# A transformer layer pair on one core: two output products as seven-product pairs, three special steps in the input pairs, five rounded places and three raw units

### Which function is being tuned?

```python
proj = jnp.einsum('bsd,dn->bsn', rms_norm(x, norm_g), w_in)         # input product, many column groups
y_a  = jnp.einsum('bsc,cd->bsd', sigmoid(o_a) * h_a * silu(z_a), w_a)
y_b  = jnp.einsum('bsc,cd->bsd', o_b * silu(z_b), w_b)
y    = sigmoid(g_a) * y_a + sigmoid(g_b) * y_b
x    = x + jnp.einsum('bsd,de->bse', y, w_out)                      # first output product
u    = _rmsnorm(x, norm_mix_g);  p = jnp.einsum('bsd,de->bse', u, w_in_2)
y    = concatenate([fourier_mix(p), dilated_attention(p)])
h    = x + jnp.einsum('bse,ed->bsd', y, w_out_2)                    # second output product
a    = jnp.square(relu(jnp.einsum('bsd,df->bsf', _rmsnorm(h, norm_mlp_g), w_up)))
out  = _rmsnorm(h + jnp.einsum('bsf,fd->bsd', a, w_down), norm_final_g)
```

### What was edited?

- The middle two chunks of both output products become one pair each, with special steps 2, 3 and 5 (new `pair_mid` and `projection_mid` on each engine). Token sums are made in the first chunk, from groups 1, 4 and 6.
- The first five input pairs have special steps 2, 3 and 5 instead of 2 and 5 (first pair) or 3 and 5 (the others); the other three stay at 2 and 5.
- The ring of raw units goes from four to three, that of rounded places from four to five (six to seven in the MLP); the last four pieces keep places of their own.
- Up to the MLP, the sums of a unit's weight blocks are made behind that unit's own first and second piece, no longer behind the first piece of the unit before it; a raw unit is then free after its third piece. In the MLP they are made behind the second piece of the unit before.

```diff
-RING = 4
+RAW = 3
+RING = 5
+END = 4
+PAIRS_MID = 2
+SUM_AT_MID = (2, 3, 5)
+ORDER_MID = (0, 2, 1, 4, 3, 6, 5, 7)
-GROUPS_IN = (1, 4)
-SUM_AT_IN = [(2, 5)] + [(3, 5)] * 4 + [(2, 5)] * 3
+GROUPS_IN = (1, 4, 6)
+SUM_AT_IN = [(2, 3, 5)] * 5 + [(2, 5)] * 3
-        raw = place("raw", [P, RING, 2 * PIECE], f32, 0)
-        w_hi = place("w_hi", [P, RING, PIECE], f32r, 32)
-        w_lo = place("w_lo", [P, RING, PIECE], f32r, 48)
+        raw = place("raw", [P, RAW, 2 * PIECE], f32, 0)
+        w_hi = place("w_hi", [P, RING, PIECE], f32r, 24)
+        w_lo = place("w_lo", [P, RING, PIECE], f32r, 44)
...
-            sp.dma_start(raw[:, 3, :], stream[3]).then_inc(raw_landed[3], 16)
-            sp.dma_start(nat[:, 0, :], x_v[:, 0, :]).then_inc(x_ready[0], 16)
-            for u in range(RING, UNITS):
-                sp.wait_ge(w_rest, FIRST_PIECE[u - RING] + 2)
-                sp.dma_start(raw[:, u % RING, :], stream[u]).then_inc(raw_landed[u % RING], 16)
-                if u == RING:
+            for u in range(RAW, UNITS):
+                sp.wait_ge(w_rest, FIRST_PIECE[u - RAW] + (3 if u - RAW in SUM_UNITS_IN else 2))
+                sp.dma_start(raw[:, u % RAW, :], stream[u]).then_inc(raw_landed[u % RAW], 16)
+                if u == RAW:
+                    sp.dma_start(nat[:, 0, :], x_v[:, 0, :]).then_inc(x_ready[0], 16)
+                if u == RAW + 1:
                     sp.dma_start(nat[:, 1, :], x_v[:, 1, :]).then_inc(x_ready[1], 16)
...
+            def pair_mid(m):                                        # TensorE
+                whole, mixed = parts_in
+                pe.wait_ge(t_by_dve, by_dve.at())
+                for step in range(STEPS):
+                    kt = 2 * ORDER_MID[step]
+                    if step == SUM_AT_MID[0]:
+                        pe.wait_ge(proj_read, chunk.at() * 2)
+                    if step in SUM_AT_MID:
+                        i = SUM_AT_MID.index(step)
+                        sum_step(kt, whole, mixed, a_hi, a_lo, xs_mid_his[i], xs_mid_los[i], len(GROUPS_IN) * (m + 1) + i + 1,
+                                 i == 0, i == len(SUM_AT_MID) - 1)
+                    elif step == STEPS - 1:
+                        end_step(kt, whole, a_hi, a_lo)
+                    else:
+                        plain_step(kt, whole, a_hi, a_lo, first=step == 0)
+                chunk.add(2)
+
+            def projection_mid(m, head, before, tail):
+                def slot(j):
+                    if j == 1:
+                        pe.wait_ge(part_read, 5 * (PAIRS_IN + m) + 5)
+                    tail(j)
+                project(a_hi, a_lo, slot=head, before=before)
+                pair_mid(m)
+                project(a_hi, a_lo, slot=slot, free=(part_read, 5 * (PAIRS_IN + m) + 1))
...
-            projection(y_head, y_before, r_tail)
+            projection_mid(0, y_head, y_before, r_tail)
...
-            projection(mix_slot, mix_before, m_tail)
+            projection_mid(1, mix_slot, mix_before, m_tail)
...
-                    if u + 1 in SUM_UNITS and piece.n == FIRST_PIECE[u]:
-                        sum_weights(u + 1)
+                    if u in SUM_UNITS_IN and piece.n == FIRST_PIECE[u]:
+                        first_sums(u)
+                    if u in SUM_UNITS_IN and piece.n == FIRST_PIECE[u] + 1:
+                        other_sums(u)
+                    if u + 1 in SUM_UNITS and u >= UNITS_MLP and piece.n == FIRST_PIECE[u] + 1:
+                        first_sums(u + 1)
+                        other_sums(u + 1)
...
+            def pair_mid(m):                                        # VectorE
+                for step in range(STEPS):
+                    def slot(j):
+                        if step == SUM_AT_MID[-1] + 1:
+                            join_mixed_mid(m, j)
+                    if step == STEPS - 1:
+                        join_whole_mid(m)
+                    pieces(4 if step in SUM_AT_MID else 2, slot=slot)
+                chunk.add(2)
...
+            def projection_mid(m, head, g, other):
+                def first_slot(j):
+                    head(j)
+                    if 5 <= j:
+                        rest_of_x_mid(m, j - 5)
+                    if 4 <= j <= 6:
+                        sum_x_mid(m, j - 4)
+                pieces(slot=first_slot)
+                if m == 0:
+                    dve.wait_ge(x_again, 16)
+                add_chunk(0, other)
+                pair_mid(m)
+                def last_slot(j):
+                    if j < 2:
+                        add_joined(j, other)
+                    turn_tail(j, g)
+                pieces(slot=last_slot)
+                add_chunk(3, other)
```

More of the change, by code:

```diff
@@ L34 @@
 UNITS_MLP = UNITS - N_SLABS * 32
+PAIRS_MID = 2
+FIRST_MID = (1 + 4 * 30 + 14 + 4 * 8 + 4, UNITS_MLP - 12)
+SUM_AT_MID = (2, 3, 5)
+ORDER_MID = (0, 2, 1, 4, 3, 6, 5, 7)
 UNITS_IN = 1 + 4 * 6
 PAIRS_IN = 8
-GROUPS_IN = (1, 4)
-SUM_AT_IN = [(2, 5)] + [(3, 5)] * 4 + [(2, 5)] * 3
-ORDER_IN = [(0, 2, 1, 3, 5, 4, 6, 7) if at[0] == 2 else (0, 2, 3, 1, 5, 4, 6, 7) for at in SUM_AT_IN]
+PAIRS_PRE = PAIRS_IN + PAIRS_MID
+GROUPS_IN = (1, 4, 6)
+SUM_AT_IN = [(2, 3, 5)] * 5 + [(2, 5)] * 3
+ORDER_IN = [(0, 2, 1, 3, 5, 4, 6, 7) if len(at) == 2 else (0, 2, 1, 4, 3, 6, 5, 7) for at in SUM_AT_IN]
 def _sum_units():
     units = [UNITS_IN + STEPS * p + i for p in range(PAIRS_IN) for i in SUM_AT_IN[p]]
+    units += [first + i for first in FIRST_MID for i in SUM_AT_MID]
     first = [UNITS_MLP + 32 * (q // 2) + 16 + STEPS * (q % 2) for q in range(PAIRS)]
@@ L51 @@
 SUM_UNITS = _sum_units()
-SUMS_IN = 2 * PAIRS_IN
+SUM_UNITS_IN = [u for u in SUM_UNITS if u < UNITS_MLP]
+SUMS_IN = sum(len(at) for at in SUM_AT_IN)
+SUMS_PRE = SUMS_IN + len(SUM_AT_MID) * PAIRS_MID
+SUMS_VO = sum(len(at) for at in SUM_AT_IN[:5])
 def _pieces():
@@ L76, in place_of @@
         return piece % RING
-    if piece >= PIECES - RING:
-        return piece % RING + RING_DEEP
+    if piece >= PIECES - END:
+        return piece - (PIECES - END) + RING_DEEP
     n = (piece - DEEP) % RING_DEEP
@@ L204, in build @@
         xs_lo = place("xs_lo", [P, 2, 4, P], f32r, 148.25)
+        xs_hi_3 = place("xs_hi_3", [P, 4, P], f32r, 176.25)
+        xs_lo_3 = place("xs_lo_3", [P, 4, P], f32r, 178.25)
+        xs_his = [xs_hi[:, 0], xs_hi[:, 1], xs_hi_3]
+        xs_los = [xs_lo[:, 0], xs_lo[:, 1], xs_lo_3]
         joined = place("joined", [P, 4, CW], f32, 152.25)
@@ L231, in build @@
         y2 = place("y2", [P, TT, H_2 * HD_2], f32, 136)
+        xs_mid = place("xs_mid", [P, 4, P], f32, 126)
+        joined_mid = place("joined_mid", [P, 4, CW], f32, 128)
+        xs_mid_hi = place("xs_mid_hi", [P, 2, 4, P], f32r, 136)
+        xs_mid_lo = place("xs_mid_lo", [P, 2, 4, P], f32r, 140)
         q2_t = place("q2_t", [P, H_2, TOK], f32, 144.25)
@@ L238, in build @@
         m_lo = place("m_lo", [P, KT, TOK], f32r, 128)
-        w_hi_end = place("w_hi_end", [P, RING, PIECE], f32r, 64)
-        w_lo_end = place("w_lo_end", [P, RING, PIECE], f32r, 80)
+        w_hi_end = place("w_hi_end", [P, END, PIECE], f32r, 64)
+        w_lo_end = place("w_lo_end", [P, END, PIECE], f32r, 80)
         w_hi_deep = place("w_hi_deep", [P, 2, PIECE], f32r, 144.25)
@@ L249, in build @@
         hi_places = [w_hi[:, i, :] for i in range(RING)] + [w_hi_deep[:, i, :] for i in range(2)]
-        hi_places += [w_hi_end[:, i, :] for i in range(RING)]
+        hi_places += [w_hi_end[:, i, :] for i in range(END)]
         lo_places = [w_lo[:, i, :] for i in range(RING)] + [w_lo_deep[:, i, :] for i in range(2)]
-        lo_places += [w_lo_end[:, i, :] for i in range(RING)]
+        lo_places += [w_lo_end[:, i, :] for i in range(END)]
         e_at = 180.25
@@ L269, in build @@
         stg2 = place("stg2", [P, TT, CW], f32, at + 4)
+        xs_mid_hi_3 = place("xs_mid_hi_3", [P, 4, P], f32r, at)
+        xs_mid_lo_3 = place("xs_mid_lo_3", [P, 4, P], f32r, at + 2)
+        xs_mid_his = [xs_mid_hi[:, 0], xs_mid_hi[:, 1], xs_mid_hi_3]
+        xs_mid_los = [xs_mid_lo[:, 0], xs_mid_lo[:, 1], xs_mid_lo_3]
         at += 8
@@ L341, in w_sums @@
         def w_sums(i):
-            if i < 2 * 5:
+            if i < SUMS_VO:
                 return w_sum_vo[:, i % 2, :]
-            return (w_sum_z if i < SUMS_IN else w_sum)[:, i % 2, :]
+            return (w_sum_z if i < SUMS_IN else w_sum_vo if i < SUMS_PRE else w_sum)[:, i % 2, :]
         def par_c(name, i=0):
@@ L359, in build @@
         early_x = sem("early_x")
-        raw_landed = [sem(f"raw_landed{i}") for i in range(RING)]
+        raw_landed = [sem(f"raw_landed{i}") for i in range(RAW)]
         w_rounded = sem("w_rounded")
@@ L1153, in pair @@
                 if q:
-                    pe.wait_ge(part_read, 5 * (PAIRS_IN + q - 1) + 1)
+                    pe.wait_ge(part_read, 5 * (PAIRS_PRE + q - 1) + 1)
                 else:
@@ L1174, in _ @@
             sums = Tally()
-            sums.add(len(GROUPS_IN))
+            sums.add(len(GROUPS_IN) * (1 + PAIRS_MID))
```

(135 more changed lines are left out.)

20 lines of the change are left out of this document (10 added, 10 removed).

### What does the profiler show before the change?

How to read it: one execution, slowest core, us unless ns; L and a number is a source line. 1 busy time by engine, 2 the same in 40 slices (tenths; PEclk the granted TensorE clock), 3 DMA queues, 4 the chain that set the end, 5 groups by cost and what they waited for, 6 DMA issues and landing times.

```text
span 2093.8 us, 25113 instructions
## 1 busy us (share of the span) xinstructions
PE 2079.1 (99%) x10018; PEld 1745.8 (83%) x10018; DVE 1465.3 (70%) x1911; ACT 1124.3 (54%) x1471; POOL 69.4 (3%) x85
## 2 busy tenths in 40 slices
PE   9999999999999999999999999999999999999998
PEld 7888888888888888888888888888888888888886
DVE  6877888886555786556554455566896896797794
ACT  6555555555544675554454454354564565465463
POOL 0000000000000020000000000000010000000000
PEclk9999999999999999999999999999999999999999
DMA  8545455565466534465755542455476477567564
GB/s 334 184 179 206 176 207 215 184 237 202 168 225 201 190 142 161 141 226 197 300 185 185 190 161 101 161 201 183 180 239 231 163 236 239 180 218 255 183 211 134
DMA packets 62196, 413.88 MB, mean 198 GB/s; under 512 B 7040, under 2 KB 7680, under 8 KB 14720
## 3 DMA queue, kind: packets, MB, share of 16 engines
q1 hardware_dynamic: 53856, 382.71, 50.9%
q0 software_dynamic: 7648, 28.84, 4.9%
q10 hardware_dynamic: 576, 0.73, 0.1%
HBM read 394.69 MB, written 8.39 MB: 193 GB/s over the span
## 4 chain that ended last, share of the span: by engine, by line
PE 96%; DVE 1%; ACT 1%; issue 1%; DMA 0%; SPq 0%; POOLq 0%; POOL 0%; DVEq 0%; ACTq 0%
PE proj L661 15%; PE proj L663 15%; PE proj L662 14%; PE proj L1117 11%; PE proj L1121 6%; PE proj L760 5%; PE proj L762 5%; PE proj L761 5%; PE tbank L762 2%; PE tbank L760 2%; PE tbank L761 2%; PE tbank L616 2%; PE bank_a L760 1%; PE bank_a L762 1%; PE bank_a L761 1%; PE bank_b L760 1%
## 5 line engine op out<-in xcount | busy, mean ns | idle before, releaser
L1837 DVE TENSOR_TENSOR w_lo<-raw,w_hi 128x1024 fp32r<-128x1024 f32 (+1 forms) x627 | 738.6, 1193 | 484.8 <-ACT w_hi L1226 477.8
L1226 ACT ACTIVATE w_hi<-raw 128x1024 fp32r<-128x1024 f32 (+1 forms) x627 | 640.7, 1034 | 695.9 <-PE proj L663 439.9
L661 PE MATMUL proj<-w_hi,a_both 128*128 128x512 f32 x1216 | 487.2, 401 | 1.7 <-DVE a_both L1924 1.7
L663 PE MATMUL proj<-w_hi,a_both 128*128 128x512 f32 x1216 | 474.9, 391 | 0.0
L662 PE MATMUL proj<-w_lo,a_both 128*128 128x512 f32 x1216 | 473.6, 389 | 0.0
L663 PEld LDWEIGHTS proj<-w_hi,a_both 128*128 128x128 f32 x1216 | 228.2, 188 | 49.3
L661 PEld LDWEIGHTS proj<-w_hi,a_both 128*128 128x128 f32 x1216 | 228.6, 188 | 46.9 <-DVE a_both L1924 2.5
L662 PEld LDWEIGHTS proj<-w_lo,a_both 128*128 128x128 f32 x1216 | 228.7, 188 | 44.9
L1117 PE MATMUL proj<-a_both,w_hi 128*128 128x512 f32 x672 | 160.6, 391 | 0.3 <-DVE a_both L1883 0.3
L1117 PEld LDWEIGHTS proj<-a_both,w_hi 128*128 128x128 f32 x672 | 123.6, 188 | 24.4 <-DVE a_both L1883 0.5
L1837 DVE TENSOR_TENSOR w_lo_deep<-raw,w_hi_deep 128x1024 fp32r<-128x1024 f32 x86 | 98.3, 1164 | 45.9 <-ACT w_hi_deep L1226 45.8
(11 more groups left out here) (531 smaller groups left out, 3160.6 us busy)
## 6 DMA issues: line engine op xcount, KB each, us to landing
raw<-stream SPq DMA_DIRECT2D x358, 1024.0 KB, 4.8
nat<-stg POOLq DMA_DIRECT2D x35, 256.0 KB, 8.4
nat<-x SPq DMA_DIRECT2D x2, 1024.0 KB, 16.8
z_store<-z POOLq DMA_DIRECT2D x1, 2048.0 KB, 7.8
ga_store<-z POOLq DMA_DIRECT2D x1, 2048.0 KB, 12.3
gb_store<-z POOLq DMA_DIRECT2D x4, 512.0 KB, 7.1
yb<-z_store POOLq DMA_DIRECT2D x4, 512.0 KB, 9.4
ga<-ga_store POOLq DMA_DIRECT2D x1, 2048.0 KB, 8.1
```

What stands on the lines that cost most here:

```text
L661: nc.tensor.matmul(banks[t][:, :], ah, wh, start=first, stop=False)
L663: last = nc.tensor.matmul(banks[t][:, :], al, wh, start=False, stop=end)
L1226: A(hi_places[s][:, 0:width], src, ACT.Copy).then_inc(w_rounded, 1)
L1837: V.tensor_tensor(lo_places[s][:, 0:width], src, hi_places[s][:, 0:width].bitcast(f32), SUB).then_inc(w_rest, 1)
```

### What were the times without the change?

| | |
|---|---|
| time, median of 3 | 2094.62 us (2094.43 to 2094.69) |
| profiled execution, its time | 2095.64 us |
| its span | 2093.8 us |
| PE (matmul) busy | 2079.1 us, 99% |
| DVE (VectorE) busy | 1465.3 us, 70% |
| ACT (ScalarE) busy | 1124.3 us, 54% |
| granted TensorE clock | 0.999 |
| TensorE's waits in all | 6.2 us in 7 waits, longest 2.4 us |

### What happened to the run time?

Run time stayed within half a per cent, up by 0.31%.

The changed kernel takes 2100.76 us (median; 2100.49 to 2103.2) against 2094.58 us: ratio 1.0031, 95% interval 1.0021 to 1.0041. It is slower by 6.2 us. Its profiled execution took 2103.08 us with a span of 2101.3 us; the span of before was 2093.8 us, so the two traces differ by 7.5 us. Two of the six executions, the profiled one among them, took 2103 us and the others 2100.5 to 2100.9 us, so that the trace holds some 2 us more than the median.

What follows compares the result with a forecast made beforehand. TensorE was taken to bound the kernel wherever the change acts. The sum was 2094.6 - 7.5 (matmuls saved) + 2 (waits in input pairs) = 2089.1 us, range 2086.0 to 2093.5.

Steps and rivals of the forecast that it cites:

- the matmuls saved: Input pairs and new pairs: 11 plain steps turned special remove 33 matmuls at 0.227 us, saving 7.5 us.
- the waits in the input pairs: Five input pairs: pieces of step 3 come about when needed, 0.5 us of wait per pair, 2 us in all.
- the output products have VectorE 54 of 86 us busy and lose nothing: Both output products: VectorE, busy 54 of 86 us, was claimed to cost no time there.
- The rival named in the prediction: MLP pairs: three raw units delay loads, 2 us lost in each of seven, 2103 us; chance of slower overall 0.10.

### Why was the prediction wrong?

The forecast was 2089.1 us, faster; measured was 2100.76 us, slower by 6.2 us (ratio 1.0031, 1.0021 to 1.0041).

**The main cause.** The new pairs in the output products need sums of token blocks, and these were placed in three slots one after the other at the end of the chunk before the pair: VectorE makes the sums, ScalarE rounds them in the same slot, VectorE takes the rest in the next. Each engine runs its own program in order, so ScalarE stood at its rounding, up to 3.8 us each time and 21.3 us in six, until VectorE came to the sums, and rounded no weights meanwhile. A piece of weights then took up to 5.38 us, where TensorE uses one in 2.72 us. VectorE's lead over TensorE fell from 8.4 to 1.1 us in the three slots ahead of the first pair, so that almost none was left for the special steps; TensorE waited 5 us in each of the two pairs, and they took 49.7 and 48.4 us where two plain chunks take 43.5 us and the matmuls of a pair 41.5 us. With ScalarE's rounding moved one slot later and nothing else, the kernel took 2092.3 us and 2.9 us of TensorE's waits in the pairs were left of 10.5. With the rounding in its old slots but reading a constant, so that ScalarE stood for nothing and VectorE's work was kept, it took 2092.0 us and 2.6 us were left. With the sums, roundings and rests spread over slots 2 to 7 of that chunk it took 2087.8 us, both pairs took 41.8 us, and no wait was left in them; so the smaller part, some 3 us of waits, was VectorE's own work in three slots in a row.

**Right: the matmuls saved.** The sum was 33 matmuls at 0.227 us, 7.5 us. With the token sums spread over the chunk, and so with no wait left in the new pairs, removing the 33 matmuls gained 7.0 us (2087.79 against 2094.79 us).

**Right in kind, too high in size: the waits in the input pairs.** 2 us were estimated, at 0.5 us in each of five pairs (which makes 2.5 us), because a third special step takes VectorE from 34.9 to 39.4 busy us of 42. VectorE came to 39.1 us, and TensorE's waits there were 0.3, 0.2 and 0.2 us, 0.7 in all. The input pairs as a whole went from 339.2 to 336.5 us; 15 matmuls are 3.4 us.

**The step that failed: "the output products have VectorE 54 of 86 us busy and lose nothing".** It took the mean load of a stretch as a measure of its slack, and looked at one engine alone. Where the time was lost neither engine was loaded: in two rounds of the exchange, 10.76 us ahead of the first of the new pairs, VectorE was busy for 7.2 us and ScalarE for 3.2 us; in that pair itself it was 41.2 and 24.0 of 49.5 us. What was short was the order of two programs: the loop from ScalarE's rounding through VectorE's rest and sums back to ScalarE. The diff showed it (sums and rounding of the same index in the same slot on two engines), and the prices in the trace before would have given it: 1.22 us for the rest of a piece, 0.7 us for the rest of the sums, 1.9 us for the sums, and on ScalarE 0.6 us and 1.05 us, 5.5 us in all against the 5.38 us measured. The input pairs have the same sums, but their rounding stands three slots behind the sums for two of the three groups and one behind for the third, and ScalarE waits there for 0.4 us in all. In the Trainium skill, the page "TensorE: Matmul & The Clock Gate", section "Architectural detail: the array is 16× 32×32, not 1× 128×128", says that ScalarE and VectorE are strictly first in, first out; the trace agrees, with 3.80 us in which ScalarE had weights to round behind the instruction that waited.

**The rival named in the prediction was not it.** It put a loss of 14 us into the MLP, from three raw units instead of four, and its 2103 us lies near the measured time by chance: the MLP took 687.0 us before and 687.1 us after. With both output products put back to four plain chunks and the three raw units kept, the kernel took 2091.4 us, faster than before (ratio 0.9983, 0.9974 to 0.9993). Late weights were not it either: at the first output product three units took 11 to 13 us to land instead of some 5 us, at the second none did, and the second pair lost nearly as much as the first.

**What the account does not close by waits alone.** The two new pairs lost 98.1 - 83.0 = 15.1 us against their matmuls; the waits that the trace lists in them are 10.5 us. In the first pair TensorE's granted clock fell as well, to 0.61 on the mean of the 3 us from 1041, after 13 us with five waits in them: matmuls came every 0.43 us, the 1.2 GHz level, for some 3.4 us, and were back near 0.23 us, 2.4 GHz, from 1045.3. Nine matmul spacings took 3.64 us there instead of 2.04 us; that is 1.6 us. After each of the ten waits the first matmuls also start late, by some 0.3 us beyond the listed wait, 3 us in all. Together these are 15.1 us; the 0.3 us is read from the spacings behind the waits, and no run isolates it or the clock.

### What carries over to other kernels?

Where two in-order engines hand a value back and forth, add up the loop of one hand-over (all that stands between on both programs) and hold it against the pace of the engine that they feed; mean busy shares of either engine do not show it. Put the consumer's instruction one slot or more behind the producer's, and leave slots free between hand-overs, so that neither queue's other work stands behind the wait. Look at what comes right behind as well: here five places gave a lead of 8.4 us, which outlasted the lag of 7.3 us but left nothing for the special steps behind it.

### What did the runs show of the hardware?

In the changed kernel TensorE's granted clock fell in the first of the two new pairs and not in the second, which had nearly the same waits (5.1 and 5.4 us, the longest 2.0 us in both). The Trainium skill, page "TensorE: Matmul & The Clock Gate", section "What's actually happening", says that the throttled state is the default and activity releases it. The first pair is in keeping with it: the clock was at 0.61 on the mean from 1041 to 1044, TensorE was busy throughout, and from 1047 it was at 1.00 again. The second pair, which kept 1.00, shows that such waits do not bring the fall every time.
